# Two more SBUF places for whole expert weight blocks, and buffers on 512-byte boundaries

**Profile.** How to read it: one execution, slowest core, us unless ns; L and a number is a source line. 1 busy time by engine, 2 the same in 40 slices (tenths; PEclk the granted TensorE clock), 3 DMA queues, 4 the chain that set the end, 5 groups by cost and what they waited for, 6 DMA issues and landing times.

```text
span 1306.6 us, 17981 instructions
## 1 busy us (share of the span) xinstructions
PE 1245.4 (95%) x7640; PEld 898.2 (69%) x7640; DVE 607.8 (47%) x814; ACT 473.4 (36%) x643; POOL 206.1 (16%) x207
## 2 busy tenths in 40 slices
PE   7999999999999999999899999987999899999985
PEld 6999997887799999889673434334898684343332
DVE  6645446855676665556661111105467661111103
ACT  5543444556445444324330111114477441111101
POOL 0000000320399992021000000000033100000000
PEclk9999999999999999979899999998999999999998
DMA  9555553541455555413689999999532579999994
GB/s 383 197 179 190 192 174 136 184 152 65 169 192 175 182 194 185 177 65 119 246 336 388 423 421 421 421 418 389 189 110 98 204 289 389 424 420 421 421 420 198
DMA packets 49045, 338.32 MB, mean 259 GB/s; under 512 B 5440, under 2 KB 5440, under 8 KB 10176
## 3 DMA queue, kind: packets, MB, share of 16 engines
q1 hardware_dynamic: 47232, 330.53, 65.6%
q10 hardware_dynamic: 1728, 6.55, 1.3%
HBM read 336.02 MB, written 1.05 MB: 258 GB/s over the span
## 4 chain that ended last, share of the span: by engine, by line
PE 87%; DMA 6%; DVE 4%; ACT 2%; issue 1%; SPq 0%; ACTq 0%; DVEq 0%
PE pb L179 85%; DMA ring<-in_moe_w 4%; DMA XN<-in_ln_b 1%; DMA ring<-in_ffn_w 1%; DVE Xs L1540 1%; DVE halves L309 1%; DVE Xs L412 0%; PE pb L1994 0%; ACT halves L301 0%; PE pb L373 0%; DVE XN L349 0%; DVE Xs L414 0%; DVE Xs L1535 0%; DVE p L1700 0%; DVE SM L1516 0%
## 5 line engine op out<-in xcount | busy, mean ns | idle before, releaser
L309 DVE TENSOR_TENSOR halves<-ring,halves 128x2048 fp32r<-128x2048 f32 (+1 forms) x122 | 285.3, 2354 | 130.8 <-ACT halves L301 130.5
L179 PE MATMUL pb<-XTh,halves 128*128 128x256 f32 x1856 | 338.7, 283 | 5.6 <-DVE XTl L401 3.6
L179 PEld LDWEIGHTS pb<-XTh,halves 128*128 128x128 f32 x1856 | 291.2, 192 | 8.6 <-issue 4.1
L179 PE MATMUL pb<-XTl,halves 128*128 128x256 f32 x928 | 262.3, 283 | 0.0
L301 ACT CAST halves<-ring 128x2048 fp32r<-128x2048 f32 (+1 forms) x122 | 227.7, 1873 | 81.3 <-PE pb L179 75.7
L179 PE MATMUL pb<-ring,gather 128*64 128x512 f32 x784 | 178.2, 596 | 1.8 <-DMA ring<-in_moe_w 1.8
L179 PEld LDWEIGHTS pb<-XTl,halves 128*128 128x128 f32 x928 | 177.8, 192 | 0.9
L179 PE MATMUL pb<-halves,XTh 128*128 128x512 f32 x512 | 160.1, 394 | 0.7 <-DVE XTl L396 0.7
L179 PEld LDWEIGHTS pb<-ring,gather 128*64 128x64 f32 x784 | 54.5, 137 | 102.2 <-issue 101.5
L2127 DVE TENSOR_TENSOR slots_h<-slots_silu,pb 128x256 f32<-128x256 f32 x32 | 13.5, 422 | 236.7 <-ACT slots_silu L2089 236.7
L179 PE MATMUL pb<-halves,HTh 128*128 128x512 f32 x352 | 110.8, 396 | 0.0
(11 more groups left out here) (357 smaller groups left out, 1440.3 us busy)
## 6 DMA issues: line engine op xcount, KB each, us to landing
ring<-in_moe_w SPq DMA_DIRECT2D x140, 1024.0 KB, 16.3
ring<-in_ffn_w SPq DMA_DIRECT2D x66, 1024.0 KB, 4.9
extra<-in_moe_w SPq DMA_DIRECT2D x44, 1024.0 KB, 15.5
ring<-in_w_tok SPq DMA_DIRECT2D x10, 1024.0 KB, 4.9
ring<-in_ple_gate SPq DMA_DIRECT2D x8, 1024.0 KB, 4.8
ring<-in_w_out SPq DMA_DIRECT2D x4, 1024.0 KB, 4.9
ring<-in_ab_out SPq DMA_DIRECT2D x4, 1024.0 KB, 5.0
ring<-in_moe_w SPq DMA_DIRECT2D x8, 512.0 KB, 25.9
```

The source lines that it names most:

```text
L179: return e.matmul(out, l, r, start=start, stop=stop, **kw)
L309: e.tensor_tensor(l, raw_of(n), h.bitcast(F32), ALU.subtract).then_inc(*low.mark(n))
```

**Old kernel.**

- time, median of 3 runs: 1304.94 us (1304.3 to 1305.15)
- the profiled execution, span: 1306.6 us
- busy: PE: 1245.4 us, 95%
- busy: DVE, ACT, POOL: 607.8, 473.4, 206.1 us
- HBM read: 336.02 MB, mean 258 GB/s
- chain that ended last: PE 87%, DMA 6%, DVE 4%, ACT 2%
- `ring<-in_moe_w`, 1024 KB, x140: 16.3 us from issue to landing
- `extra<-in_moe_w`, 1024 KB, x44: 15.5 us
- `ring<-in_ffn_w`, 1024 KB, x66: 4.9 us

**Task.**

```python
def grouped_moe(x, router_w, router_bias, w1, w3, w2):
    ...
    h = jax.nn.silu(jnp.einsum('td,edf->etf', xt, w1)) * jnp.einsum('td,edf->etf', xt, w3)
    h = h * gates.T[:, :, None].astype(h.dtype)
    y = jnp.einsum('etf,efd->td', h, w2)
...
    for i in range(DEPTH_2):
        j = i // 2
        if i % 2 == 0:
            h = x @ ab_w_in[j]
            out_a = s5_mixer(...)
            out_b = pool_mixer(h[..., D_A:], pool_w[j], pool_scale[j])
            mix = jnp.concatenate([out_a, out_b], axis=-1) @ ab_w_out[j]
        else:
            mix = stick_breaking_attention(x @ sb_w_qkv[j]) @ sb_w_out[j]
        x = layer_norm(DEEPNORM_ALPHA * x + mix, ln_mix_g[i], ln_mix_b[i])
        ple = (p[i] @ ple_w_proj[i]) * jax.nn.sigmoid(x @ ple_w_gate[i])
        ffn = grouped_moe(x, router_w, router_bias, moe_w1[i], moe_w3[i], moe_w2[i])
        x = layer_norm(DEEPNORM_ALPHA * x + ffn + ple, ln_ffn_g[i], ln_ffn_b[i])
```

**Patch.** The kernel asks for 512 bytes per partition of GpSimd DMA scratch where the default took 16384, so the kernel's memory begins lower. Its base and the start of the working memory (`rest`) are rounded up to multiples of 512 bytes, where the base was a multiple of 64 bytes. The extra places become 6: the two new ones lie in the working memory and are free when `w_glu` or `sb_out` 3 is used. The router's small `logits_t` moves out of their way. To free semaphores for the new places, signals of the attention mixer that are raised by the same engine share one semaphore.

```diff
-EXTRA = 4
+EXTRA = 6
...
-        base = -(-nc.sbuf_base // 64) * 64
+        base = -(-nc.sbuf_base // 512) * 512
...
-        rest = mem[0]
+        rest = -(-mem[0] // 128) * 128
...
-                latest[RING + SPLIT:] = [n - 1, n - 1, left, left]
+                latest[RING + SPLIT:] = [n - 1, n - 1, left, left, left, left]
...
-        extra = [place(f"extra{i}", at, SCOLS) for i, at in enumerate((xt_at, xt_at + 2048, rest + 11520, rest + 13568))]
+        extra = [place(f"extra{i}", at, SCOLS) for i, at in enumerate((xt_at, xt_at + 2048, rest + 11520, rest + 13568, rest + 15744, rest + 17792))]
...
-        sv_kept, sq_kept, sk_kept = signal("sv_kept"), signal("sq_kept"), signal("sk_kept")
...
+        stick_pe, stick_act, stick_dve = line("stick_pe"), line("stick_act"), line("stick_dve")
+        sv_kept, sq_kept, sk_kept = signal("sv_kept", stick_act), signal("sq_kept", stick_act), signal("sk_kept", stick_dve)
...
-        LGT = place("logits_t", rest + 15680, 256)
+        LGT = place("logits_t", rest + 2048, 256)
...
-    nc = _bacc.Bacc("TRN2", target_bir_lowering=False, num_devices=1)
+    nc = _bacc.Bacc("TRN2", target_bir_lowering=False, num_devices=1, dynamic_dma_scratch_size=512)
```

More of the change, by code:

```diff
@@ L1559, in build @@
         SV3 = SV.rearrange("p (t d) -> p t d", t=2)
-        sv_kept, sq_kept, sk_kept = signal("sv_kept"), signal("sq_kept"), signal("sk_kept")
[L1561 to L1564, removed]
+        stick_pe, stick_act, stick_dve = line("stick_pe"), line("stick_act"), line("stick_dve")
+        sv_kept, sq_kept, sk_kept = signal("sv_kept", stick_act), signal("sq_kept", stick_act), signal("sk_kept", stick_dve)
+        sb_z, sb_kept, sb_exp, sb_log = signal("sb_z", stick_pe), signal("sb_kept", stick_dve), signal("sb_exp", stick_act), signal("sb_log", stick_act)
+        sb_keep, sb_strict, sb_sum = signal("sb_keep", stick_dve), signal("sb_strict"), signal("sb_sum", stick_pe)
+        sb_after, sb_masked, sb_w = signal("sb_after", stick_dve), signal("sb_masked"), signal("sb_w", stick_act)
+        sb_o, o_high, o_low = signal("sb_o", stick_pe), signal("o_high", stick_act), signal("o_low", stick_dve)
         def diag(x):
```

**Outcome.** The edit saved 1.1% of the run time.

| | before | after |
|---|---|---|
| time, median of 4 runs each | 1304.62 us (1301.62 to 1305.15) | 1287.16 us (1285.29 to 1290.86) |
| profiled execution, span | 1306.6 us | 1289.0 us |
| PE busy | 1245.4 us | 1237.1 us |
| HBM read | 336.02 MB, 258 GB/s | 336.02 MB, 262 GB/s |

The kernel became faster by 1.1%: ratio of the times 0.9888, 95% interval 0.9873 to 0.9903. The medians differ by 17.5 us and the two profiled spans by 17.6; 9.5 were forecast.

The account below looks back on a forecast made before the run. The prediction took the rate-limited weight stream at 421 GB/s to set the end of both expert stages, with TensorE catching up. Sum: 1304.9 - 10.0 (waits) + 0.5 (bias load) = 1295.4 us, range 1291.5 to 1301 us.

Parts of the forecast that it names:

- The argument: Both expert stages: two more blocks land in idle queue time before them, the rate-limited stream stays ahead, 5.0 us per stage.
- the 10.0 forecast: Both expert stages together: TensorE's waits for blocks shrink by 5.0 of 5.1 and 5.0 of 6.7 us, 10.0 us.
- TensorE's waits leave at most 1.8 us more to win: Expert stages: beyond the 10.0 us, alignment's faster stream can win only the remaining waits, at most 1.8 us.
- the bias load: After the first mixer: two early blocks issued before the norm's bias load lengthen VectorE's 3.9 us wait, 0.5 us added.
- may lift the stream's rate a little: Weight stream in the expert stages: alignment may raise its 421 GB/s slightly, worth at most 1.8 us more.
- The rival: Before both stages: blocks served first delay bias, perhaps projection weights; bias and gain 5 us later, about 1308 us; slower 0.05.

**Why the forecast had the direction and missed the size.**

The forecast was 1295.4 us, 9.5 less than before; measured were 1287.16, 17.5 less than the 1304.62 of the same comparison.

**The main cause is the two places; the alignment, all buffers on multiples of 512 bytes, is a second one.** With the places alone, in the old alignment, the waits of TensorE for expert blocks fell from 11.8 to 2.5 us, and the two expert stages lasted 11.7 us less in the profile (239.15 and 239.28 us, before 244.89 and 245.25), of 13.4 us that the whole change takes there. With the alignment alone 7.2 us of waits remained and the stages lasted 4.6 us less. By the profiled spans the places alone are worth 12.1 of the 17.6 us. The timed runs alone don't rank the two: 1293.83 us with the places and 1294.53 with the alignment, each against 1301.41, have overlapping intervals. With one place instead of two, aligned, the kernel took 1290.55 us where both gave 1285.89, on one chip.

The argument was that two more blocks land while the queues are idle before the stage, and that the stream, limited by its rate, stays two blocks ahead to the end of it: 5.0 us per stage. In the kernel with the places alone the rate stayed at 421 GB/s, the queues had moved 2.1 MB more when the first stage began, and in the second the stream ran dry 5.3 us earlier after the stage's start (an estimate from 2 us windows). The waits fell by 3.8 and 5.5 us, 9.3 for the 10.0 forecast. So the mechanism holds, and nearly its size; that the time came out below the range has other reasons.

**The step that failed** is the bound that whatever the alignment does, "TensorE's waits leave at most 1.8 us more to win". As a count of waits it held: 11.1 us of them went, 1.1 more than the 10.0. But it put everything else at nothing, without a reason, and in the place of at most 1.8 us the runs showed 3.4 us more in the stages, 2.5 in the feed-forwards and 1.8 between the stages.

*A wait can cost more than its length.* In the first stage 5.1 us of waits went, and 7.0 us of time. In the kernel before TensorE's granted clock fell behind the waits (windows; the last three columns are the clock, the DMA share and GB/s):

```profile
865.00:870.00 5.00, 3.00 (x10) 1.23 (x12) 0.00 (x0) 0.00 (x0) 0.00 (x0) 0.77 1.02 422
870.00:875.00 5.00, 5.00 (x23) 1.93 (x22) 0.75 (x1) 0.69 (x1) 0.00 (x0) 0.89 1.01 419
```

0.77 and 0.89 of full speed over 5 us each are, as an estimate, 0.23 x 5 + 0.11 x 5 = 1.7 us. After the change TensorE doesn't pause there and both windows are at 1.00. The stage is worth waits and clock together, 5.1 + 1.7 = 6.8 of 7.0. In the second stage, where the clock stayed at 1.00 although one wait lasted 3.2 us, the waits fell by 6.0 us and the stage by 6.4. So a wait doesn't always bring the clock down. All eight profiles fit this account: of their 16 expert stages, 14 last 237.8 to 238.6 us when their waits for blocks are taken off, whatever the alignment. The other two are the first of the kernel before (239.8) and the second with the alignment alone (240.0), in which the clock fell. In the stages, then, the alignment acts through the waits only.

*The alignment shortens matmuls.* The down matmuls of the two feed-forwards (`halves` against HTh and HTl) went from 398 to 389 ns (median), their busy time from 110.8 + 69.6 to 108.9 + 68.5 us. The second feed-forward ends 2.4 us earlier, and up to the first expert stage the kernel gains 2.5 us, though both profiles have the dip of the clock told below. With the places alone that gain is 0.05 us; with the alignment alone the feed-forwards are as short as after the change.

*The mixer between the stages* took 1.8 us less, which no term had. In 10 us around the norm that opens this stretch the granted clock was 0.68 and 0.64 before (900 to 910 us) and 0.76 and 0.90 after (890 to 900 us), which is 3.4 and 1.7 us lost, as an estimate. With the alignment alone it was 0.63 and 0.69, 3.4 us as before, and the stretch took 0.8 us less; with both parts or with one place and the alignment, where 1.7 us were lost, it took 1.8 to 2.0 less. With the places alone, also at 3.4 us lost, it took 0.4 less. So at most 0.8 us go with the alignment, and the rest goes with the clock. What kept the clock up there is open.

Term by term: stages 13.4 for 10.0, no loss by the bias load for 0.5, feed-forwards 2.5 for 0, mixer 1.8 for 0. That is 3.4 + 0.5 + 2.5 + 1.8 = 8.2 us more than forecast. The 3.4 are 1.1 of waits, 1.7 of the clock and 0.6 that isn't accounted for.

**The places and the alignment overlap.** Alone they take 11.7 and 4.6 us off the stages, together 13.4, as with 0.7 us of waits left little remains to win there. The faster stream, 427 for 421 GB/s, is a lead that grows through the stage. That the alignment "may lift the stream's rate a little" was right: 1.4%.

**The rival was wrong.** It had the two early blocks delay the bias of the first mixer's norm by up to 5 us, those of the second stage delay its projection weights, and so take the gain back. The load landed in 13.5 us where it had taken 13.7, and VectorE waited 3.9 us for it in both kernels, with four expert blocks issued ahead of it instead of two. The stretch before the second stage got shorter, not longer. So the load doesn't wait until the blocks issued ahead of it are done. By the Trainium skill (DMA: Bandwidth & Descriptors, Queues, rings and completion order) each DMA engine takes turns between the queues that have work for it, packet by packet; the trace agrees in so far as two more blocks ahead of the load didn't lengthen it.

**One source of scatter.** In 560 to 580 us, in the first mixer, the granted clock falls to about half (0.50 to 0.52 in the first 10 us, where the lower of the two levels, 1.2 of 2.4 GHz, is 0.50) in some executions of the same kernel and not in others; in 550 to 560 us TensorE was busy 9.32 of 10 us in both cases. The two profiles of the changed kernel, without it and with it:

```profile
560.00:570.00 10.00, 9.81 (x178) 8.43 (x171) 6.50 (x12) 1.16 (x2) 2.86 (x3) 1.00 0.02 4
570.00:580.00 10.00, 9.32 (x54) 7.90 (x53) 9.76 (x21) 5.57 (x6) 3.17 (x3) 1.00 0.36 114
```

```profile
560.00:570.00 10.00, 10.00 (x192) 9.50 (x188) 3.15 (x7) 0.00 (x0) 0.00 (x0) 0.50 0.01 3
570.00:580.00 10.00, 10.00 (x48) 8.03 (x41) 9.52 (x19) 3.63 (x4) 4.69 (x5) 0.91 0.11 27
```

The bias load starts at 614.53 us in the first and 619.00 in the second, 4.5 us apart. Timed runs of one kernel spread as much (1285.29 to 1290.86 us), so a part worth 2 us has to be read from the lengths of the stages. The profile of the kernel before has the dip too (0.52), so the comparison of the two spans is fair. With the places alone two of four executions were some 5 us longer than the others at a lower mean clock (0.987 against 0.992); the profiled one is of them and has the dip. Of the thirteen of the kernel before beside it one was as much longer (1306.66 us at 0.984, median 1301.41). The two shorter executions with the places lie 10 us below that median, nearer to the 11.7 of the stages than the 7.6 of the medians. Of the profiles, three of the four with every buffer aligned lack the dip, none of the four others; whether alignment makes it rarer isn't settled.

**What to carry to other kernels.**

A stream that is limited by its rate at the end of a stage gains from every place that can be filled in idle time before the stage: each is worth about the time of one block until the waits run out, here 1.9 to 2.9 us per place and stage in the mean (one place added, aligned; two, unaligned). Price such waits by the whole stage: matmuls at a low clock can follow them, here in two of the stages. When memory is laid out anew, look at the durations of matmuls and the rate of the stream in stages that the change wasn't meant for, and note how far apart, and not only where, the two operands of a matmul begin.

**What the runs showed of the hardware.**

- The DMAs' rate into SBUF followed the alignment of the places: 421 GB/s with all places off a 512-byte boundary (by 128 or 448 bytes), 423 with 14 of 18 off, 427 with 4 off and with none off. All these offsets are also off a multiple of 256 bytes. The Trainium skill (DMA: Bandwidth & Descriptors, How a descriptor splits into AXI transactions) has a descriptor cut at multiples of 256 bytes, with one more transaction where the start is off, and tells it for the read. Here it is the place written to that is off; the direction agrees, but the step is 1.4%, less than the 3% that 33 for 32 transactions would make as an estimate.
- A 128x512 fp32 matmul took 389 ns (median) when the moving and the stationary buffer began at the same offset modulo 512 bytes, be it 0 or 128, 393 when they began 128 bytes apart and 398 when 320 apart. These are the only three distances measured, each in kernels built for another question. The matmuls of the gathered tokens (128x64 by 128x512), whose stationary operand also lies in the working memory, had a median of 592 ns in every kernel, so they didn't move with it.
- Of 16 expert stages TensorE's granted clock fell in two, behind waits for blocks (0.77 and 0.89, 0.81 and 0.85 in 5 us windows), with single matmuls up to 1061 ns for a median of 592; it cost about 1.7 us each time. In another stage it stayed at 1.00 behind a wait of 3.2 us.
- GpSimd's DMA scratch could be cut from 16384 to 512 bytes per partition in a kernel without GpSimd DMAs, with the time up to the expert stages unchanged (655.45 and 655.50 us).
